# A state-space output stage on one Trainium2 core: step widths in a tile of their own, and exponents from single-pass products

### What is the reference?

```
a_cs = jnp.cumsum(dtc * a.reshape(g, r), axis=2)
seg = a_cs[:, :, :, None] - a_cs[:, :, None, :]
decay = jnp.exp(jnp.where(lower[:, :, None, None], seg, -jnp.inf))
cb = jnp.einsum('bcign,bcjgn->bcijg', cc, bc)
w = cb[..., None] * decay * dtc[:, :, None]
y_diag = jnp.einsum('bcijgr,bcjgrp->bcigrp', w, xc)
y_off = jnp.einsum('bcqgn,bcgrpn->bcqgrp', cc, h_in) * jnp.exp(a_cs)[..., None]
```

### Which lines change?

- **Exponents in two parts.** `da` is split once into a rounded part `da_hi` and a rest `da_lo` (float32r, the single-pass format), and `seg` and `tri` become float32r. POOL makes four selects in a step instead of two, PE eight single-pass matmuls of 512 columns instead of four float32 ones.
- **Step widths in a tile of their own.** ACT no longer scales the C.B product. `widths` makes `dd`: for each of 8 heads, the strict triangle `tri[:, 1]` times the difference `ddt` of the two directions' step widths plus the backward width (Identity with scale and bias). It doesn't depend on the C.B product, and runs two steps ahead.
- **C.B last, from PSUM.** `weights` on DVE is now two instructions of 1024 elements: exponentials times `dd`, then times the C.B product, read straight from bank 5 and repeated over 8 heads. The eight `scalar_tensor_tensor` and `masked` are gone.
- **Own step.** On the diagonal `dd` holds the backward width alone. The forward one, times the diagonal of C.B, goes into a table `q.skips`, one column set for each chunk, that `gate` in `ssm_out` uses in place of `q.skip`. Four small DVE instructions in a chunk (`own_steps`) fill it.
- **Order.** `parts` is split: `scaled` now stands ahead of `weights` on DVE, `summed` behind it. On PE `segments` of the next chunk stands ahead of the states' products and no longer behind `products`; L2263's result goes to bank 0 alone; the loads have three semaphore pairs and `x` is loaded last.

```diff
-        tri = st.sb("tri", [P, 2, P])
-        cb = st.sb("cb", [P, 2, 2, SG, P])
-        step = st.sb("step", [P, 2, 2, SH])
-        seg = st.sb("seg", [P, 2, 2, HPG, P])
-        cd = st.sb("cd", [P, 2, HPG, P])
+        tri = st.sb("tri", [P, 2, P], F32R)
+        da_hi, da_lo = st.sb("da_hi", [P, 2, NB, SH], F32R), st.sb("da_lo", [P, 2, NB, SH], F32R)
+        step = st.sb("step", [P, 2, 2, 2, SH])
+        seg = st.sb("seg", [P, 2, 2, 2, HPG, P], F32R)
+        ddt = st.sb("ddt", [P, NB, SH])
+        dd = st.sb("dd", [P, 2, HPG, P])
...
-                    sp.dma_start(bT[:, u], g.bT.rearrange("(k p) t -> p k t", p=P)[:, :, rows]).then_inc(ld[u], 16)
-                    sp.dma_start(cT[:, u], g.cT.rearrange("(k p) t -> p k t", p=P)[:, :, rows]).then_inc(ld[u], 16)
-                    sp.dma_start(x[:, u], g.xs[rows, :]).then_inc(ld[u], 16)
+                    sp.dma_start(bT[:, u], g.bT.rearrange("(k p) t -> p k t", p=P)[:, :, rows]).then_inc(ld_c[u], 16)
+                    sp.dma_start(cT[:, u], g.cT.rearrange("(k p) t -> p k t", p=P)[:, :, rows]).then_inc(ld_c[u], 16)
                     for d in range(2):
-                        sp.dma_start(hin[:, u, d], g.hin[d, bass.ds(n, 1)].squeeze(0)).then_inc(ld[u], 16)
+                        sp.dma_start(hin[:, u, d], g.hin[d, bass.ds(n, 1)].squeeze(0)).then_inc(ld_h[u], 16)
+                    sp.dma_start(x[:, u], g.xs[rows, :]).then_inc(ld_x[u], 16)
...
-                            last = pe.matmul(PS[:, 1 + 2 * (k % 2) + half, :], tri[:, d],
-                                             seg[:, k % 2, d, 4 * half:4 * half + 4].rearrange("p h i -> p (h i)"),
-                                             start=(d == 0), stop=(d == 1))
+                            for part in range(2):
+                                last = pe.matmul(PS[:, 1 + 2 * (k % 2) + half, :], tri[:, d],
+                                                 seg[:, k % 2, d, part, 4 * half:4 * half + 4].rearrange("p h i -> p (h i)"),
+                                                 start=(d + part == 0), stop=(d + part == 2))
...
+                segments(0, 0, first=True)
                 products(0, 0)
-                segments(0, 0, first=True)
                 def body(n, u, more):
                     for k in range(SG):
                         if k + 1 < SG:
                             segments(n, k + 1)
-                        pe.wait_ge(t_ok, 12 * n + max(0, 3 * k - 1))
+                        elif more:
+                            segments(n + 1, 0)
+                        if k == 0:
+                            wait_alone(pe, ld_h[u], 16 * n + 32 - 16 * u)
+                        pe.wait_ge(t_ok, 12 * n + 3 * k)
                         for d in range(2):
                             last = pe.matmul(PS[:, 6 + d, :], cT[:, u, k], hin[:, u, d, 512 * k:512 * k + 512], start=True, stop=True)
                         last.then_inc(off_mm, 1)
+                        pe.wait_ge(wt_ok, 4 * n + k + 1)
                         if more and k == SG - 1:
-                            pe.wait_ge(t_ok, 12 * n + 9)
+                            pe.wait_ge(own_ok, 4 * n + 1)
                             products(n + 1, 1 - u)
-                            segments(n + 1, 0)
-                        pe.wait_ge(wt_ok, 4 * n + k + 1)
+                        if k == 0:
+                            wait_alone(pe, ld_x[u], 8 * n + 16 - 8 * u)
+                        pe.wait_ge(t_ok, 12 * n + 3 * k + 1)
                         for h in range(HPG):
                             c0 = 512 * k + HD * h
-                            last = pe.matmul(PS[:, 5 - 5 * (k % 2), HD * h:HD * h + HD], wt[:, k % 2, h],
-                                             x[:, u, c0:c0 + HD], start=True, stop=True)
+                            last = pe.matmul(PS[:, 0, HD * h:HD * h + HD], wt[:, k % 2, h], x[:, u, c0:c0 + HD], start=True, stop=True)
                         last.then_inc(yd_mm, 1)
...
-                    pool.tensor_copy(step[:, u], q.da[:, :, bass.ds(n, 1), :].squeeze(2)).then_inc(step_ok, 1)
+                    for part, da in enumerate((da_hi, da_lo)):
+                        pool.tensor_copy(step[:, u, :, part], da[:, :, bass.ds(n, 1), :].squeeze(2).bitcast(F32)).then_inc(step_ok, 1)
...
-                        pool.affine_select(out=seg[:, k % 2, d],
-                                           in_=step[:, u, d, HPG * k:HPG * k + HPG].unsqueeze(2).to_broadcast([P, HPG, P]),
-                                           compare_op=ALU.is_ge, fill=0.0, base=0, pattern=[[0, HPG], [up, P]],
-                                           channel_multiplier=-up).then_inc(seg_ok, 1)
+                        for part in range(2):
+                            last = pool.affine_select(out=seg[:, k % 2, d, part],
+                                                      in_=step[:, u, d, part, HPG * k:HPG * k + HPG].unsqueeze(2).to_broadcast([P, HPG, P]),
+                                                      compare_op=ALU.is_ge, fill=0.0, base=0, pattern=[[0, HPG], [up, P]],
+                                                      channel_multiplier=-up)
+                        last.then_inc(seg_ok, 1)
...
+                pool.sem_inc(y_ok, 1)
+                pool.wait_ge(lo_ok, 1)
                 steps(0, 0)
...
-                def exps(n, u, k, first=False):
-                    c = 4 * n + k
-                    act.wait_ge(cb_ok, 2 * n + 2)
-                    if not first:
-                        act.wait_ge(wt_ok, c - 1)
+                def widths(n, k, before):
+                    act.wait_ge(wa_ok, before)
                     for h in range(HPG):
                         hh = HPG * k + h
-                        last = act.activation(cd[:, k % 2, h], cb[:, u, 1, k], ACT.Copy, scale=at(q.dt, 1, n, hh, hh + 1))
-                    last.then_inc(cd_ok, 1)
-                    act.wait_ge(seg_mm, 2 * c + 2)
+                        last = act.activation(dd[:, k % 2, h], tri[:, 1].bitcast(F32), ACT.Identity,
+                                              scale=ddt[:, bass.ds(n, 1), hh:hh + 1].squeeze(1), bias=at(q.dt, 1, n, hh, hh + 1))
+                    last.then_inc(dd_ok, 1)
+                def exps(n, k):
+                    act.wait_ge(seg_mm, 8 * n + 2 * k + 2)
                     act.activation(decay(k), decay(k), ACT.Exp).then_inc(ex_ok, 1)
-                exps(0, 0, 0, first=True)
+                act.copy(da_hi[:], q.da[:]).then_inc(hi_ok, 1)
+                act.wait_ge(tri_ok, 2)
+                act.wait_ge(ddt_ok, 1)
+                widths(0, 0, 0)
+                exps(0, 0)
+                widths(0, 1, 0)
                 def body(n, u, more):
-                    for k in range(1, SG):
-                        exps(n, u, k)
-                    if more:
-                        exps(n + 1, 1 - u, 0)
+                    for k in range(SG):
+                        if k + 1 < SG:
+                            exps(n, k + 1)
+                        elif more:
+                            exps(n + 1, 0)
+                        if k + 2 < SG:
+                            widths(n, k + 2, 4 * n + k + 1)
+                        elif more:
+                            widths(n + 1, k - 2, 4 * n + k + 1)
                 chunks(act, body)
...
-                def masked(n, u):
-                    dve.wait_ge(cb_mm, n + 1)
-                    for d in range(2):
-                        dve.tensor_tensor(cb[:, u, d], PS[:, 5, :].rearrange("p (k i) -> p k i", k=SG),
-                                          (g.upper, g.lower)[d][:].unsqueeze(1).to_broadcast([P, SG, P]), ALU.mult).then_inc(cb_ok, 1)
-                def weights(n, u, k, free):
+                def weights(n, k, free):
                     c = 4 * n + k
                     dve.wait_ge(yd_mm, free)
-                    dve.wait_ge(cd_ok, c + 1)
-                    for h in range(HPG):
-                        hh = HPG * k + h
-                        last = dve.scalar_tensor_tensor(out=wt[:, k % 2, h], in0=cb[:, u, 0, k],
-                                                        scalar=at(q.dt, 0, n, hh, hh + 1), in1=cd[:, k % 2, h],
-                                                        op0=ALU.mult, op1=ALU.add)
-                    last.then_inc(cw_ok, 1)
-                    dve.wait_ge(cw_ok, c + 1)
+                    dve.wait_ge(dd_ok, c + 1)
                     dve.wait_ge(ex_ok, c + 1)
                     both = wt[:, k % 2].rearrange("p (b h) i -> p b (h i)", b=2)
-                    dve.tensor_tensor(both, decay(k), both, ALU.mult).then_inc(wt_ok, 1)
-                def parts(n, k):
+                    dve.tensor_tensor(both, decay(k), dd[:, k % 2].rearrange("p (b h) i -> p b (h i)", b=2), ALU.mult).then_inc(wa_ok, 1)
+                    dve.wait_ge(wa_ok, c + 1)
+                    dve.wait_ge(cb_mm, n + 1)
```

(39 more changed lines are left out.)

35 lines of the change are left out of this document (18 added, 17 removed).

### Where does the old version spend its time?

The page is one execution under the profiler, slowest core; times in us unless marked ns, Lnnn a source line. Parts: engine busy times, 40 slices in busy tenths (PEclk is TensorE's granted clock), DMA queues, the critical chain, the costliest instruction groups (busy, mean ns, idle before and its releaser), DMA issues. The chain is left out here.

```text
span 4334.9 us, 61183 instructions
## 1 busy us (share of the span) xinstructions
PE 3734.7 (86%) x23175; PEld 3059.2 (71%) x23175; DVE 1608.8 (37%) x2578; ACT 1225.2 (28%) x2108; POOL 1127.5 (26%) x688
## 2 busy tenths in 40 slices
PE   8689999796899999976989987688599449999996
PEld 1358888773499998976989973344355349998995
DVE  0226556435321122114014439688544451122112
ACT  1314444413222322324222220233222212322332
POOL 0010000010244554442110017233200024554552
PEclk9799999997899999997999998799699669999998
DMA  6200000126688888852212239333433438788875
GB/s 238 80 14 10 8 10 9 44 78 228 234 299 302 283 281 298 300 175 74 74 51 82 78 103 385 141 131 131 182 138 121 170 110 302 273 291 299 297 267 209
DMA packets 354968, 736.79 MB, mean 170 GB/s; under 512 B 24381, under 2 KB 82194, under 8 KB 342226
## 3 DMA queue, kind: packets, MB, share of 16 engines
q1 hardware_dynamic: 316016, 629.03, 40.3%
q0 software_dynamic: 25504, 73.15, 5.9%
q10 hardware_dynamic: 13378, 33.69, 2.0%
HBM read 636.83 MB, written 98.99 MB: 170 GB/s over the span
## 5 line engine op out<-in xcount | busy, mean ns | idle before, releaser
L1401 POOL TENSOR_TENSOR moe_wd_lo<-moe_wd,moe_wd_hi 128x2048 fp32r<-128x2048 f32 x128 | 575.1, 4526 | 13.4 <-ACT moe_wd_hi L1499 12.8
L1460 PE MATMUL banks<-moe_xT,mix_wg 128*128 128x144 f32 x4096 | 522.3, 288 | 3.3 <-ACT moe_xT L1493 3.3
L1460 PEld LDWEIGHTS banks<-moe_xT,mix_wg 128*128 128x128 f32 x4096 | 514.8, 191 | 6.8 <-issue 4.1
L1460 PE MATMUL banks<-moe_xT,mix_wu 128*128 128x144 f32 x4096 | 517.4, 286 | 0.0
L1460 PEld LDWEIGHTS banks<-moe_xT,mix_wu 128*128 128x128 f32 x4096 | 508.2, 190 | 0.0
L1559 DVE TENSOR_TENSOR moe_hid_p<-moe_sg,banks 128x96 f32<-128x96 f32 (+1 forms) x96 | 23.4, 244 | 885.5 <-ACT moe_sg L1515 885.5
L1499 ACT CAST moe_wd_hi<-moe_wd 128x2048 fp32r<-128x2048 f32 x128 | 236.5, 1896 | 35.1 <-DMA moe_wd<-in_moe_w_down 34.8
L1391 POOL DMA_INDIRECT res<-moe_sg,moe_id_s x32 | 51.8, 1619 | 710.3 <-DVE moe_sg L1577 710.3
L97 PE MATMUL banks<-moe_wd_hi,moe_hid_hi 128*128 128x512 f32 x512 | 205.7, 402 | 0.0
L97 PE MATMUL banks<-h_hi,conv_w_hi 128*128 128x384 f32 x576 | 195.5, 339 | 11.6 <-DVE conv_w_lo L1966 10.8
L98 PE MATMUL banks<-moe_wd_lo,moe_hid_hi 128*128 128x512 f32 x512 | 202.6, 396 | 0.0
(11 more groups left out here) (380 smaller groups left out, 7605.2 us busy)
## 6 DMA issues: line engine op xcount, KB each, us to landing
mix_wg<-in_moe_w_gate SPq DMA_DIRECT2D x64, 2048.0 KB, 7.9
mix_wu<-in_moe_w_up SPq DMA_DIRECT2D x64, 2048.0 KB, 12.8
moe_wd<-in_moe_w_down SPq DMA_DIRECT2D x64, 2048.0 KB, 15.2
start_m_w<-in_w_mod SPq DMA_DIRECT2D x12, 2048.0 KB, 8.8
topk_m_w<-in_w_mod SPq DMA_DIRECT2D x12, 2048.0 KB, 10.3
states_x<-d_xs SPq DMA_DIRECT2D x18, 1024.0 KB, 9.9
d_hin<-states_h ACTq DMA_DIRECT2D x18, 1024.0 KB, 8.8
ssd_hin<-d_hin SPq DMA_DIRECT2D x18, 1024.0 KB, 9.7
```

The costliest lines, as they stand in the source:

```text
L1401: pool.tensor_tensor(wd_lo[:, half, ks], wd[:, half, ks], wd_hi[:, half, ks].bitcast(F32), ALU.subtract).then_inc(dlo_ok, 1)
L1460: last = pe.matmul(PS[:, bank, CAP * (f - a):CAP * (f - a + 1)], w[:, f // 4, k, P * (f % 4):P * (f % 4) + P], xT[:, k, :], start=(k == 0) ...
```

### How fast was the old version?

| | us |
|---|---|
| median of three runs | 4339.77 (4338.96 to 4340.88) |
| the profiled execution, by the device's time | 4336.56 |
| its span in the profile | 4334.9 |
| of it, `ssm_outputs`: first load started to last store started | 2728.7 to 3082.7 |

### What did the forecast say?

DVE set the pace inside a chunk, a serial chain at its end; afterwards POOL with its chain would. Savings of 87.0 (chunks), 11.9 (start) and 5.6 (end), 104.5 us off 4339.8, gave 4235 us, range 4212 to 4268.

### What happened to the run time?

The edit saved 2.3% of the run time.

| | us |
|---|---|
| before, median of four runs | 4339.36 (4338.56 to 4340.88) |
| after, median of four runs | 4238.51 (4232.63 to 4245.43) |
| ratio | 0.9768, 95% interval 0.9751 to 0.9785 |
| profiled execution after, and its span | 4239.26, 4236.7 |

The change saves 101 us; the forecast was 104.5. In the profiled execution the stage runs from its first load at 2729.8 to its last store at 2981.0, 251.2 us where it was 354.0: 102.8 less. The stage began 1.1 us later, and the rest of the program after it took 3.5 us more, so the span is 98.2 shorter. The next stage, which reads the new skip table, has no part in these 3.5 us: from its first load to its last product with the table are 241.2 us, 241.0 before.

What follows compares the result with a forecast made beforehand.

Steps and rivals of the forecast that it cites:

- What goes from DVE: Eight scalar_tensor_tensor (4.85 us a step), two maskings and the chunk-end chain go; DVE falls from 7.95 to under 5 us.
- The ring: POOL build, PE products, DVE sum, POOL addition: 7.4 us build to addition, 13.1 for two steps, 26.7 a chunk.
- Start and end: Stage's ends: first finishing addition 11.9 us earlier; after step 32 began, 17.1 us against 22.7, 5.6 less.
- PE's low clock: Rival: PE at 1.2 GHz after waits; half the time 4295 to 4310 us, all the time 4385; chance 5%.
- The own step: Rival: two DVE products with both inputs in SBUF block beside POOL selects; 0.9 us a chunk, 4243; chance 10%.
- ACT's widths: Eight widths on ACT take 2.44 us a step, or 0.45 each with bias; hidden either way.
- The alternation: Sign: finishing additions on POOL alternately some 7.3 and 5.7 us apart, with a wait in every second step.
- Segment matmuls that are not single-pass: Rival: PE's segment products go at 0.43 us each; 28.7 to 29.3 us a chunk, 4255; chance 6%.
- POOL alone: Rival: POOL's own work sets the pace, not the chain; 23.3 us a chunk, 4208; chance 7%.
- Dear float32r selects: Rival: POOL selects writing float32r take 2.26 us each; 41.8 us a chunk, slower at 4366; chance 6%.
- Costed at nothing: Loads, three semaphore pairs, the next stage's skip table and bank 0 for all weights' products were given no cost.

Runs made afterwards that it cites:

- the repetition: The kernel after, unchanged, run once more beside the one with two more matmuls a step on PE: 4240.35 us, ratio 0.9775 to the kernel before.

### Why was the prediction right, point by point?

- **What goes from DVE**, and that POOL and its ring follow as the bound: right. DVE has 18.6 to 19.5 us a chunk, the forecast's 4 x 4.4 and 1.7 are 19.3. The two products take 1213 and 1224 ns where 1.22 us was taken, from the earlier trace rows. That they don't block beside POOL was right too, but the earlier trace rows were no ground for it, since L2359 never ran beside POOL's work (in that step it starts at 2922.42, and POOL's selects end at 2921.20).
- **The ring:** forecast 7.4 us from build to addition, measured 7.5; selects 4.4 forecast, 4.22 measured (the row that had POOL beside a still DVE in the earlier trace rows was the better one). Two steps were to take 13.1 us and a chunk 26.7. A chunk at clock 1.00 takes 26.3, and the mean of the eight is (2964.05 - 2748.29) / 8 = 26.97. Two errors cancel in the mean, by luck: the ring at full clock is 0.4 us a chunk shorter than taken (selects 0.36 less, addition and copies 0.25 less, build to addition 0.2 more), the low clock adds 0.7.
- **Start and end:** the first addition starts 18.5 us after the first load where it was 30.7, 12.2 less (forecast 11.9). From the 33rd addition to the end are 16.9 us (forecast 17.1, before 22.7). With 8 x (37.57 - 26.97) = 84.8 that makes 102.8; the stage lost just this.
- **PE's low clock: the step that failed.** The prediction said that waits of about 1 us leave the clock at 2.4 GHz, from one wait of 0.75 in the earlier trace rows. That doesn't follow from one wait: steps with waits of 0.36 to 1.27 and then 0.9 us were followed by the low clock seven times in two executions, and others with the same waits were not. It gave all of the low clock 5% and priced half-time at 60 us or more; what came was in between: three chunks of eight (four in the repetition), 1.3 to 2.5 us each, 6 us in all. A rival priced only at its extremes has no place for that.
- **The own step:** its second product (L2391), with both operands in SBUF, took 0.96 to 1.01 us in four of the nine chunks and 0.19 in the others. So it was blocked as the rival said, by some 0.8 us, but the chunks with it at full clock take 26.2 to 26.3 us and those without 26.2 to 26.4: DVE had that time to spare, and the rival's 0.9 a chunk didn't come.
- **ACT's widths** were sized at 2.44 us for eight, or 0.45 each with the bias; they take 3.18, 481 ns each. ACT has 16.4 us of 26.3 a chunk, so they are hidden as said. The Trainium skill's page "ScalarE: Activation LUTs", section "What ACT_TABLE_LOAD costs", gives 186 ns, 0.833 an element and some 93 for each operand read through a pointer, which makes an estimate of 479 ns for 128 elements with scale and bias; the trace agrees with its 481.
- **The alternation** of 7.3 and 5.7 us between additions: in the profiled execution the first chunk has 6.99, 6.29, 6.70, 6.22, in the repetition 6.15, 7.20, 5.81, 7.11. Two steps take 12.9 to 13.4 in both. So the repetition alternates much as forecast, with POOL waiting 0.3 and 1.7 us in turn, while in the profiled execution it waits 0.8 to 1.3 us in every step of the first chunk. The ring fixes the sum of two steps and not how it is split.
- **Segment matmuls that are not single-pass** were forecast at 28.7 to 29.3 us a chunk and 4255, **POOL alone** at 23.3 and 4208. Both cases could be built: 28.7 and 4254.25, 23.47 and 4209.81. **Dear float32r selects** didn't come: 1.05 us, the price of the float32 ones. The 4526 ns of the earlier trace rows belong to an instruction with two inputs.
- **Costed at nothing** and found so: loads inside the loop end no wait of note, bank 0 for all weights' products ends one wait of 1.0 us in the stage, and the product of `gate` in the next stage has a median of 2293 ns where it had 2291.

### What carries over to other kernels?

When a producer works two steps ahead in the same queue as the last consumer, follow the ring from it and back and divide by two steps; the busy times alone gave 23.3 us here and the ring 26.7. Then ask what stands in the ring that needn't: here the states' products did, and moving them up one place on PE's queue was worth another 29 us with no work removed. Moving work from one engine to another can turn its sign with what stands beside it (16 us gained or 38 lost for the same edit), so cost such a part against the kernel in which it will stand.

### What did the hardware show that was not expected?

- Two waits of PE of about 1 us with 1.2 us of work between them can be followed by matmuls at 1.2 GHz (3.62 us for four that take 1.88), but their lengths don't tell when: 1.26 and 0.89 were and 1.28 and 0.89 weren't, 0.70 and 0.89 were and 0.75 and 0.90 weren't. Two matmuls more in each step, 0.5 us, kept the granted clock at 1.00 in all eight chunks, which together took 4.9 us less. A select of 1.05 us more in each step on POOL brought PE's clock to 0.89 and the chunk from 26.3 to 30.7 us, where it takes 28.4 with the clock held.
- An affine select that writes float32r takes as long as one that writes float32: 1.05 us for 1024 elements in a row of four.
- An activation of 128 columns with scale and bias for each partition costs 481 ns, 0.39 us from start to start, where the copy with a scale took 388 and 0.29.
